# Hybrid block on eight cores: another order of the projection loop, products moved to GpSimd, conversions in pieces, final sums later, state-space branch from slot 20

### What is the reference?

```python
h = rms_norm(x, pre_norm)                       # x: 4096 x 1024 per core
u_ssm, z_ssm, c_q, c_kv, k_rope, z_mla, q_mem, z_mem, gate_logits = split(h @ w_in)
y_ssm = gelu(s5 both directions(u_ssm));  y_ssm *= sigmoid(y_ssm @ glu_w + glu_b)
# s5: bb = z * b with z = (a - 1) / lambda (complex), a = exp(lambda * dt)
q = rms_norm(c_q, q_norm) @ w_q_up              # 8 heads, 64 + 32 (rope)
k, v = rms_norm(c_kv, kv_norm) @ w_kv_up        # latents of 256 and 128
y_mla = softmax(q k^T * scale) v                # 4096 x 4096, 8 heads
y_mem = softmax(q_mem k_mem^T * scale) v_mem    # 256 memory rows
merged = sum_i gates_i * ((silu(z_i) * y_i) @ w_branch_i)
x = x + rms_norm(merged @ w_out, post_norm)
```

### Which lines change?

The order inside each tile of stage A's loop changes on all engines, and several pieces of work move. Shown is its core; the lines left out move statements without altering them.

```diff
 # GpSimd, stage A, behind the last of the powers
+    pool.wait_ge(k.v_set.s, k.at["z"])
+    pool.wait_ge(k.d_b.s, k.d_b.n)
+    pool.wait_ge(k.a_sq.s, NT)
+    pool.wait_ge(k.q_hb.s, NT)
+    B.up(pool.tensor_tensor(out=t.tx[0], in0=k.bre[:], in1=zi, op=ALU.mult))
+    B.up(pool.tensor_tensor(out=t.tx[1], in0=k.bim[:], in1=zi, op=ALU.mult))
+    pool.wait_ge(B.s, 2)
+    B.up(pool.tensor_tensor(out=k.bre[:], in0=k.bre[:], in1=zr, op=ALU.mult))
+    B.up(pool.tensor_tensor(out=k.bim[:], in0=k.bim[:], in1=zr, op=ALU.mult))
+    pool.wait_ge(B.s, 4)
+    B.up(pool.tensor_tensor(out=k.bre[:], in0=k.bre[:], in1=t.tx[1], op=ALU.subtract))
+    B.up(pool.tensor_tensor(out=k.bim[:], in0=k.bim[:], in1=t.tx[0], op=ALU.add))
 # VectorE, stage A
-    def matrices():          # a_dve_factors, then the same six products on VectorE
...
+    var(0)
+    var(1)
+    root_x(0)
+    root_x(1)
     a_dve_params(k, t)
-    var(0)
-    root_x(0)
-    var(1)
-    root_x(1)
...
     # order in tile i before: latT/kr(i-1), root_x(i+2), hT(i+1), ka/kb/lvar(i), qa/qb(i-1),
     #   reciprocal and krs(i), qs(i-1), V(i-1), u(i-4), var(i+3)
     # order in tile i after: latT/kr(i-1), qs(i-2), V(i-2), ka/kb/lvar(i), root_x(i+2), u(i-5),
     #   reciprocal and krs(i), hT(i+1), qa/qb(i-1), var(i+3)
-        if i == NT:
-            matrices()
+        if i == NT - 6:
+            a_dve_factors(k, t)
 # ScalarE, stage A
+    sq(0)
+    sq(1)
+    root_x(0)
+    root_x(1)
     a.wait_ge(k.d_par.s, k.d_par.n)
...
     # before: root_x(i+2), QT(i-2), lsq(i), K(i-5), lrt(i), qs(i-1), lat(i), sq(i+3)
     # after:  root_x(i+2), lsq(i), K(i-5), lrt(i), lat(i), QT(i-2), qs(i-1), sq(i+3)
 # TensorE, stage A
     # before: LT(i-1), QT(i-2), K(i-5), lat(i), xT(i+1), Q(i-1), V(i-1), u
     # after:  LT(i-1), lat(i), xT(i+1), QT(i-2), K(i-5), Q(i-1), V(i-1), u
+            elif i >= 2:
+                pe.wait_ge(k.v_V.s, i - 1)
             k.p_V.up(pe.matmul(PS[7][:, :], ...))
 # stage N
-S_LEAD = 8
+S_LEAD = 20
-    resident = [(0, k.glu_w, 4)] + [(2048 + 4096 * b, k.w_br[b], 4) for b in range(3)] + [(14336, k.w_out, 8)]
+    tiles = [(k.wsc[n], k.w_in_v[:, :, cols[n]:cols[n] + 128]) for n in range(40)]
+    stay = [(0, k.glu_w, 4, 4)] + [(2048 + 4096 * b, k.w_br[b], 4, 2) for b in range(3)] + [(14336, k.w_out, 8, 2)]
+    pieces = []
+    for o, w, m, d in stay:
+        c = w.shape[1]
+        for x in range(0, m, d):
+            pieces.append((k.wrs[:, o + x * c:o + (x + d) * c]..., w...[:, x:x + d]))
+    for i, x in enumerate(pieces):
+        tiles.insert(4 * i + 4, x)
-        for n in range(3 * b, min(3 * b + 3, 45)):
+        for n in range(len(tiles) * b // 15, min(len(tiles) * (b + 1) // 15, len(tiles))):
             weights(n)
 # VectorE, stage N: tables 4 and 5 ahead of the first block, not inside it
-    for n in range(2, 4):
+    for n in range(2, 6):
         first(n)
         total(n)
-            if b == 0:
-                for n in (4, 5):
-                    first(n)
-                    total(n)
 # VectorE, stage M
                 k.v_qm.up(cp(out=t.qmT[:, n, :], in_=pb(kd, n)))
+                if n == 3 and c:
+                    final(4 * c - 1)
...
-        yield U_END + 20
-        final(4 * c + 3)
+        if c == NQ - 1:
+            final(4 * c + 3)
```

More of the change, by code:

```diff
@@ L254, in a_pool @@
     pool.wait_ge(S.s, S.n)
+    pool.wait_ge(k.v_set.s, k.at["z"])
+    pool.wait_ge(k.d_b.s, k.d_b.n)
+    pool.wait_ge(k.a_sq.s, NT)
+    pool.wait_ge(k.q_hb.s, NT)
+    zr = k.zre[:].unsqueeze(3).to_broadcast([128, 2, 32, 16])
+    zi = k.zim[:].unsqueeze(3).to_broadcast([128, 2, 32, 16])
+    B = k.q_bb
+    B.up(pool.tensor_tensor(out=t.tx[0], in0=k.bre[:], in1=zi, op=ALU.mult))
[6 more added lines that the diff above has]
+    B.up(pool.tensor_tensor(out=k.bim[:], in0=k.bim[:], in1=t.tx[0], op=ALU.add))
+    pool.wait_ge(B.s, 6)
 def a_dve_tables(k, t):
@@ L382, in a_dve_factors @@
     S.up(tt(out=k.zim[:], in0=t.tC[:], in1=t.den[:], op=ALU.mult))
-    own()
+    k.at["z"] = S.n
 def a_dve(k, t):
@@ L411, in hT @@
         k.v_hT.up(tt(out=t.hT[b % 3][:, :, (i % 4) * 128:(i % 4 + 1) * 128], in0=t.PXT, in1=k.gpre[:].unsqueeze(2).to_broadcast([128, 8, 128]), op=ALU.mult))
-    def matrices():
[L415 to L429, removed]
+    var(0)
+    var(1)
+    root_x(0)
+    root_x(1)
     a_dve_params(k, t)
-    var(0)
-    root_x(0)
-    var(1)
-    root_x(1)
     v.wait_ge(k.d_g.s, 48)
@@ L452, in a_dve @@
             k.v_kr.up(cp(out=t.krT[b % 2][64:96, cs], in_=t.PLT[64:96, 384:512]))
[L453 to L485, removed]
+        if 2 <= i < NT + 2:
+            j, b = i - 2, (i - 2) // 4
+            v.wait_ge(k.v_qr.s, 2 * j + 2)
             if j >= 2:
@@ L497, in a_dve @@
             k.v_V.up(cp(out=t.Vst[b % 2][:, :, j % 4, 0:64], in_=k.PS[7][:, :].rearrange("p (h c) -> p h c", c=64)))
[L498 to L501, removed]
-                v.wait_ge(k.d_us[bu % 2].s, 64 * (bu // 2))
-            k.v_u.up(cp(out=t.ust[bu % 2][:, i % 4, :], in_=k.PS[1][:, :]))
+        if i < NT:
+            ls = t.lats[i % 2]
+            v.wait_ge(k.a_lsq.s, 2 * i + 2)
+            k.v_kra.up(tt(out=t.ka[:], in0=k.PS[2][:, 384:416], in1=t.cc[:, i, :], op=ALU.mult))
+            k.v_kra.up(tt(out=t.kb[:], in0=k.PS[2][:, 384:416], in1=t.ss[:, i, :], op=ALU.mult))
+            k.v_lvar.up(tt(out=t.sl[:, 2:4], in0=t.sl[:, 0:2], in1=t.rdim[:], op=ALU.mult))
@@ new lines, in a_dve @@
+        if i + 2 < NT:
+            root_x(i + 2)
+        if 5 <= i < NT + 5:
+            bu, m = (i - 5) // 4, (i - 5) % 4
+            v.wait_ge(k.p_u.s, i - 4)
+            if m == 0 and bu >= 2:
+                v.wait_ge(k.d_us[bu % 2].s, 64 * (bu // 2))
+            k.v_u.up(cp(out=t.ust[bu % 2][:, m, :], in_=k.PS[1][:, :]))
+        if i < NT:
+            v.wait_ge(k.a_lrt.s, i + 1)
+            k.v_lrc.up(v.reciprocal(out=t.sl[:, 6:8], in_=t.sl[:, 4:6]))
+            v.wait_ge(k.v_kra.s, k.v_kra.n)
+            if i >= 2:
+                v.wait_ge(k.p_LT.s, i - 1)
+            k.v_krs.up(tt(out=ls[:, 448:464], in0=t.ka[:, 0:16], in1=t.kb[:, 16:32], op=ALU.add))
+            k.v_krs.up(tt(out=ls[:, 464:480], in0=t.ka[:, 16:32], in1=t.kb[:, 0:16], op=ALU.add))
+            v.wait_ge(k.v_krs.s, k.v_krs.n)
@@ new lines, in a_dve @@
+        if i + 1 < NT:
+            hT(i + 1)
+        if 1 <= i <= NT:
+            j, b = i - 1, (i - 1) // 4
+            v.wait_ge(k.p_Q.s, j + 1)
+            if j:
+                v.wait_ge(k.v_qs.s, 2 * j)
+            qv = t.PQ[:, :, 0:384].rearrange("p b (h c) -> p b h c", c=96)[:, :, :, 64:96]
+            cc = t.cc[:, j, :].unsqueeze(1).unsqueeze(1).to_broadcast([128, 2, 4, 32])
+            ss = t.ss[:, j, :].unsqueeze(1).unsqueeze(1).to_broadcast([128, 2, 4, 32])
+            k.v_qr.up(tt(out=t.qa[:], in0=qv, in1=cc, op=ALU.mult))
+            k.v_qr.up(tt(out=t.qb[:], in0=qv, in1=ss, op=ALU.mult))
@@ L547, in a_act @@
         k.a_sc.up(a.activation(out=dst[:], in_=dst[:], func=AF.Sin))
[L548 to L551, removed]
+    sq(2)
     for i in range(NI + 1):
@@ L554, in a_act @@
             root_x(i + 2)
[L555 to L560, removed]
         if i < NT:
@@ L581, in a_act @@
             k.a_lrt.up(a.activation(out=t.sl[:, 4:6], in_=t.sl[:, 2:4], func=AF.Sqrt, bias=t.epsc[:, 0:1]))
+        if i < NT:
+            a.wait_ge(k.v_lrc.s, i + 1)
+            a.wait_ge(k.v_kra.s, 2 * i + 2)
+            if i >= 2:
+                a.wait_ge(k.p_LT.s, i - 1)
+            k.a_lat.up(a.activation(out=ls[:, 0:256], in_=k.PS[2][:, 0:256], func=AF.Copy, scale=t.sl[:, 6:7]))
+            k.a_lat.up(a.activation(out=ls[:, 256:384], in_=k.PS[2][:, 256:384], func=AF.Copy, scale=t.sl[:, 7:8]))
+        if 2 <= i < NT + 2:
+            j, b = i - 2, (i - 2) // 4
+            a.wait_ge(k.p_QT.s, j + 1)
+            if j % 4 == 0 and b >= 2:
+                a.wait_ge(k.d_Qs[b % 2].s, 16 * (b // 2))
+            k.a_QT.up(a.copy(out=t.Qst[b % 2][0:96, :, (j % 4) * 128:(j % 4 + 1) * 128], in_=t.PQT[0:96]))
         if 1 <= i <= NT:
@@ L589, in a_act @@
             k.a_qs.up(a.copy(out=t.qs[j % 2][:].rearrange("p (b h) c -> p b h c", b=2)[:, :, :, 0:64], in_=qv))
[L590 to L596, removed]
         if i + 3 < NT:
@@ L634, in a_pe @@
             k.p_LT.up(pe.transpose(t.PLT[0:96, 384:512], ls[:, 384:480], k.ident_b[:]))
+        if i < NT:
+            pe.wait_ge(k.v_hT.s, i + 1)
+            if i == 0:
+                pe.wait_ge(k.d_wa.s, 16)
+                pe.wait_ge(k.v_lam.s, 4)
+            for kk in range(8):
+                inst = pe.matmul(PS[2][:, 0:416], lhsT=t.hT[b % 3][:, kk, (i % 4) * 128:(i % 4 + 1) * 128], rhs=t.wa[:, kk, 512:928], start=(kk == 0), stop=(kk == 7))
+            k.p_lat.up(inst)
+        if i + 1 < NT:
+            xT(i + 1)
         if 2 <= i < NT + 2:
@@ L650, in a_pe @@
```

(9 more changed lines are left out.)

### What did one profiled run look like?

One profiled execution on the slowest core, in us unless ns is written; L12 is line 12 of the kernel. 1 busy time (PEld: TensorE's weight loads), 2 busy tenths in 40 slices (PEclk: granted clock), 3 DMA queues, 4 the chain that ended last, 5 costly groups with the idle time before them and its releaser, 6 DMA issues.

```text
span 2325.2 us, 53081 instructions; the slowest of 8 cores (2296.0 to 2325.2 us)
## 1 busy us (share of the span) xinstructions
PE 2003.1 (86%) x17522; PEld 1118.9 (48%) x17768; DVE 1081.4 (47%) x1746; ACT 1553.5 (67%) x2148; POOL 708.5 (30%) x584
## 2 busy tenths in 40 slices
PE   1677756877888777999999999999999999999897
PEld 0444424555555545555455555555555554444343
DVE  4677765888788841232231233123123313444343
ACT  2566635877788868877787787778778774323232
POOL 2666624556666621011201210120111012121313
PEclk9899977999899989999999999999999999999999
DMA  6498663666666894843543363354336335353433
GB/s 109 126 159 224 142 161 68 109 98 109 103 113 101 138 148 104 248 127 98 172 122 96 104 201 91 98 170 125 99 105 201 91 100 159 97 168 108 140 105 100
DMA packets 241621, 298.71 MB, mean 128 GB/s; under 512 B 129040, under 2 KB 169104, under 8 KB 234640
## 3 DMA queue, kind: packets, MB, share of 16 engines
q1 hardware_dynamic: 186224, 257.54, 41.9%
q0 software_dynamic: 55136, 37.75, 11.2%
HBM read 260.28 MB, written 64.82 MB: 140 GB/s over the span
## 4 chain that ended last, share of the span: by engine, by line
PE 51%; DMA 3%; DVE 2%; issue 2%; POOL 1%; ACT 1%; another core or an unknown queue 0%; SPq 0%; DVEq 0%; ACTq 0%; POOLq 0%
PE psp L1861 22%; PE psp L1408 11%; PE psp L1901 7%; PE psp L1422 6%; PE psp L1910 3%; DMA att<-Qd 2%; PE psp L1867 1%; PE psp L1873 1%; DVE actT L1694 1%; DVE ygm L1692 1%; PE psp L1894 1%; DMA out<-ot 0%; DMA xr<-x 0%; POOL mergedT L1763 0%; DMA att<-Vd 0%
## 5 line engine op out<-in xcount | busy, mean ns | idle before, releaser
L1374 ACT ACTIVATE att<-psp 128x1024 bf16<-128x1024 f32 x1024 | 1040.1, 1025 | 315.5 <-PE psp L1408 305.1
L1408 PE MATMUL psp<-att 96*128 96x512 bf16 x2048 | 628.7, 388 | 42.9 <-DMA att<-Qd 22.0
L1861 PE MATMUL psp<-hTc,wr 128*128 128x512 bf16 x2428 | 635.6, 380 | 15.5 <-DVE actT L1689 4.5
L1422 PEld LDWEIGHTS psp<-att 128*128 128x128 bf16 x8192 | 384.5, 99 | 183.6 <-issue 31.4
L1422 PE MATMUL psp<-att 128*128 128x65 bf16 x8192 | 427.8, 196 | 9.6 <-ACT Oraw L1382 8.0
L1861 PEld LDWEIGHTS psp<-hTc,wr 128*128 128x128 bf16 x2560 | 247.8, 97 | 307.7 <-issue 16.2
L1758 POOL TENSOR_TENSOR mt<-mt,mtb 128x512 f32<-128x512 f32 x64 | 81.0, 1266 | 911.5 <-DVE mtb L1709 911.5
L1709 DVE SCALAR_TENSOR_TENSOR mtb<-th,psp 128x512 f32<-128x512 bf16 x128 | 88.0, 688 | 360.1 <-PE psp L1901 334.6
L1629 ACT ACTIVATE th<-psp,bgh 128x512 bf16<-128x512 f32 x192 | 131.4, 684 | 139.2 <-PE psp L1861 139.2
L1901 PE MATMUL psp<-actT,wbr 128*128 128x512 bf16 x733 | 201.6, 378 | 6.9 <-DVE actT L1694 4.9
L983 DVE TENSOR_TENSOR e<-psp,spw 128x1024 bf16<-128x1024 f32 x112 | 136.7, 1221 | 70.1 <-PE psp L1224 48.7
(11 more groups left out here) (266 smaller groups left out, 2508.3 us busy)
## 6 DMA issues: line engine op xcount, KB each, us to landing
wr<-wsc SPq DMA_DIRECT2D x320, 256.0 KB, 2.8
att<-Vd SPq DMA_DIRECT2D x64, 520.0 KB, 6.8
att<-Kd SPq DMA_DIRECT2D x64, 512.0 KB, 6.3
xr<-x SPq DMA_DIRECT2D x32, 512.0 KB, 4.5
out<-ot POOLq DMA_DIRECT2D x32, 512.0 KB, 5.4
xt<-x SPq DMA_DIRECT2D x24, 512.0 KB, 7.5
wsc<-w_in POOLq DMA_DIRECT2D x40, 256.0 KB, 8.9
hTd<-att SPq DMA_DIRECT2D x8, 1024.0 KB, 7.5
```

Source lines behind the costliest of these rows:

```text
L1374: k.a_exp.up(k.act.activation(out=k.ta.PT[n % 3], in_=k.PSP[n % 2][:, :], func=AF.Exp, scale=QSCALE))
L1408: inst = pe.matmul(k.PS[2 * (n % 2) + i], lhsT=t.KT[qi % 2][0:96, kt * 128:(kt + 1) * 128], rhs=t.QT[qi % 2][0:96, :], start=True, stop=True)
L1422: inst = pe.matmul(k.PS[4][:, j * 65:(j + 1) * 65], lhsT=t.PT[n % 3][:, i * 512 + j * 128:i * 512 + (j + 1) * 128], rhs=t.VA[qi % 2][:, 2 ...
L1861: inst = pe.matmul(out, lhsT=t.wr[w % W_RING][:, kk, :], rhs=hT[:, kk, :], start=(kk == 0), stop=(kk == 7))
```

### How long did it take before?

| what | value |
|---|---|
| median of 3 runs | 2324.91 us |
| the profiled execution's own time | 2326.8 us |
| its span (slowest core) | 2325.2 us |
| spans of the eight cores | 2296.0 to 2325.2 us |
| TensorE busy | 2003.1 us, 86% |
| ScalarE busy | 1553.5 us, 67% |
| VectorE busy | 1081.4 us, 47% |
| GpSimd busy | 708.5 us, 30% |
| stage A | 0 to about 328 us |
| stage N | about 329 to 922 us |
| stage M | about 922 to 2325 us |

### What was predicted before the run?

Each stage had its own limit: VectorE in the first loop, perhaps the branch's chain in the second, TensorE in the third. 2324.9 - 16 + 3 - 3 - 5 = 2304 us, range 2284 to 2320 us.

### What happened to the run time?

The edit hardly moved the run time (+0.48%).

The changed kernel takes 2337.98 us (median of 4 runs, 2334.04 to 2340.74) beside 2326.12 us of the kernel before in the same runs: ratio 1.0048, 95% interval 1.0030 to 1.0066. It is about 0.5% slower, where 2304 us was forecast.

What follows compares the result with a forecast made beforehand.

Steps and rivals of the forecast that it cites:

- The order in the loop: Stage A's 32-tile loop: VectorE holds it and its work stays; latents first takes maybe 5 us off.
- way to the other side: Branch chain alone limits second stage, 12 us added; first loop's new order costs 22 us; near 2332 us; slower: chance 0.07.
- Factors and products in the loop: First stage's loop: factors, now inside it, and GpSimd's six products give 3 us back.
- The end of stage A: TensorE waited 9.14 us for an eviction behind the six products; they leave VectorE, 9 us less.
- The start: First stage, before the loop: roots and reciprocals of tiles 0 and 1 ahead of parameter work, about 5 us less.
- The later start of the branch: Second stage: slot 20 instead of 8 hides perhaps 8 us, adds 12 slots of about 1.0 us; net +3 us.
- Conversions in pieces: Second stage: pieces take large transfers from the crowded end, -3 us.
- The last stage: Third stage, TensorE's throughout: two waits for qmT, 2 us each, and a slightly quicker clock after, -5 us.

### Why was the prediction wrong?

The main cause of the slower kernel is a wait that the new order in the 32-tile loop made. On ScalarE the square sum of tile i+3 stands last, behind a copy of Q that waits for VectorE's rope products; these products now come late in the tile, and VectorE's next step, the variance, waits for that square sum: 51.7 us in 27 waits on core 0, against 6.1 us in 7 waits before. With only the square sum moved ahead of the two Q copies the loop fell from 259 to 227 us and the kernel from 1.0048 to 0.9914 of the time before, 31 us. The second cause is the state-space branch begun at slot 20: put back to 8 alone, the kernel went to 0.9960, 20 us less. With both out it stood at 0.9835. Point by point:

- **The order in the loop, forecast at 5 us off: the step that failed.** The forecast held that VectorE bounds the loop by its work, and that this work stays. The work did stay, but the loop came to be held by VectorE's waits: it was busy 139.1 us of the 185 between 75 and 260 us on core 0 before and 120.4 us after. The forecast did not follow the circle through ScalarE. In the changed kernel the first 27 tiles took 13.7 us more than before, and with the old order of the three engines put back alone they took what they did before (208.8 against 208.9 us).
- **The forecast's way to the other side, near 2332 us.** It came close to the 2338 us measured, but by luck: it laid 22 us on the waits for hT and for the latents' root behind K's eviction. With root and eviction swapped VectorE's wait for the root fell from 16.8 to 0.8 us, and the loop by 2.5 us, no more than loops of the same program differ by. Its terms also add up to about 2335 us, not 2332 (2304, less the 3 us of the second stage, plus 12 and 22).
- **Factors and products in the loop, forecast at 3 us back.** With the old order of the engines, the step of the tile with the factors took 9.0 us instead of 7.5, and the last three steps 31.1 instead of 22.1. These last run beside GpSimd's six products, 1.93 to 2.34 us each, and there a VectorE add of 0.29 us took 2.01 us. The Trainium skill's page "GPSIMD Engine Reference", section "Specifications", says that the two engines share the SBUF interfaces, with contention when a VectorE instruction has two SBUF inputs. The trace agrees: the add, with both inputs in SBUF, was stretched, while VectorE's copy out of PSUM behind it, also beside a product, took 0.68 us as ever.
- **The end of stage A, forecast at 9 us off.** With the old loop order the stretch behind the loop fell by 9.7 us (31.5 to 21.8), as forecast. But the last tiles of that loop had grown by as much, so moving the products from VectorE, where they took 1.22 us each, to GpSimd gained next to nothing: stage A ended 1.3 us earlier than before. In the changed kernel the stretch fell by 3.4 us only. There one of the stretched adds, 2.42 us, stands behind the loop, and TensorE waited 4.36 us for it.
- **The start, forecast at 5 us off.** The first latents' matmul came at 51.6 us, against 50.7. The row scales did move ahead, but VectorE stood 8.30 us for the first square sum, because the rows had not landed, and the parameter work behind ran later (its first product at 28.37 us instead of 22.72); the multiply into hT still stands behind it.
- **The later start of the branch, forecast at 12 us lost and about 8 us, hidden waits at the head, won.** It lost 19.6 us of the second stage (565.8 to 585.4). The branch's chain is the limit, as the forecast feared, and the waits it meant to hide were already gone: tables 4 and 5, built ahead by the same change, fit into 12.27 us in which VectorE had been idle. On core 0 the first 71 us of the stage held 34 exponentials before, 42 with the start at slot 8 and 43 with slot 20. So the later start won one exponential there, while the first step of the branch's chain came 15.2 us later, and the steps from first to last took 6.1 us longer. The forecast's own figures were off as well: 34 exponentials in 63 us are 10 fewer than at the settled pace of 35 in 50 us, not 14, and 12 less 8 is 4 us, not 3.
- **The tables ahead, not in the sum at all.** With the start at slot 8 and whole conversions the second stage took 572.3 us, against 588.2 before, and the first block of the branch 25.1 to 27.6 us instead of 37.6 to 38.5. The tables were not moved alone, but nothing else differs in that stage between these two kernels, and a first stage 36 us shorter moved the second by only 1.8 us.
- **Conversions in pieces, forecast at 3 us off.** They were worth 6.5 us of the second stage. The right direction, mis-sized.
- **The last stage, forecast at 5 us off.** It took 1386.2 us, against 1389.6, but kernels whose last stage is the same program lay between 1384.8 and 1390.6, so this is not resolved. TensorE's granted clock in it was 0.99 to 1.00 in both kernels, so there was no quicker clock to gain. TensorE's waits for qmT, the copied memory queries, after the last attention slot lay between 5.3 and 7.2 us on the eight cores before and between 2.6 and 6.8 us after, less on six cores and more on two. One reason that they did not vanish stands in the changed kernel's timeline:

```profile
2081.57 1.29 DVE L1726 TENSOR_TENSOR ot<-psp,gpost 128x512 f32<-128x512 f32 x2 [3.65 <-DMA out<-ot]
```

Ahead of qmT stand not only final sums but evictions into ot that wait for an earlier store.

By medians the stages add to +14.9 - 2.8 - 3.4 = +8.7 us; the medians of the runs differ by 11.9 us, as the time is the slowest core's, and the cores do not move alike.

### What carries over to other kernels?

In a software-pipelined loop over several engines an order is judged by its circles: take each wait of the busiest engine, follow it through the other engine's program order, and see whether it leads back to that engine's own late work. A prefetch, here a square sum three tiles ahead, must not stand behind an operation that waits for such late work. Where a head start and a cure of the same waits are changed at once, count what is left for the head start: here one exponential. And when the side work's chain is the limit of a stage, as here, it should start as early as its inputs stand. Work that is moved from a busy engine to another has a price beside it too, if the two slow each other.

### What did the runs show of the hardware?

A VectorE add of 128x128 elements that takes 0.29 us alone took 1.87 and 2.01 us while GpSimd worked on f32 operands of 128x1024. Each of the two ended within 0.2 us of the end of a GpSimd product (292.84 beside 292.68 us, 294.76 beside 294.62 us), as if it had waited for it. And the memory weights, a transfer of 1024 KB, landed after 60.4 us behind whole matrices and after 23.6 us with the matrices in pieces of 512 KB spread over the stage; size and place were changed together.
